# Attention of a two-layer encoder: probabilities normalised before the value product, values as the stationary factor, head norm over partitions

## Chip, cores and metric

One Trainium2 chip, one core. The metric is the device time of one execution in microseconds. Five engines matter: TensorE (PE; its weight loads are PEld), VectorE (DVE), ScalarE (ACT), GpSimd (POOL), and SyncE (SP), which here issues all transfers. Each runs its own list of instructions in order and waits on semaphores for the others.

## What is computed

Two sequences of 256 tokens of width 1024 go through two layers. Per layer:

```python
qa, ka, va, qb, kb, vb = split(x @ w_in)              # 8 query heads and 2 key/value heads of 64, twice
oa = softmax(rope2d(rms(qa)) @ rope2d(rms(ka)).T / 8) @ va          # kind 0: global
ob = softmax_with_sink(rope1d(qb) @ rope1d(kb).T / 8, band 128) @ vb   # kind 1: window of 128, a sink per head
mix = concat(rms(oa) * out_gain_a, rms(ob) * out_gain_b) @ w_out     # rms over the 512 columns of all heads
x = layer_norm(ALPHA * x + mix)
ffn = (gelu(conv3(x @ w_up[:, :2816])) * (x @ w_up[:, 2816:])) @ w_down
x = layer_norm(ALPHA * x + ffn + sigmoid(x @ w_ple_gate + b) * (p @ w_ple))
```

All is f32. Large products are made of three products of high and low parts in the reduced format fp32r (`product`, L1194). The value product and all transposes run in plain f32.

## The kernel before

TOK is 512: four tiles of 128 tokens (t), two per sequence. Weights stream through eight slots: SP loads one of 512 KB (`load`), ACT rounds it to its high part (`body_hi`, L595), POOL subtracts to get the low part (`body_lo`, L507), TensorE uses it.

The order on TensorE is written out by hand in `pe_plan` (L68). It starts with the input projection for two of three column blocks (win, with the rotations and their transposes, rot), and then goes through 35 steps g of the attention stage. A group is one head of one sequence and kind, 32 a layer (`group`, L349): kind 0 is g below 16, sequence 0 comes first, eight heads each. The step of group g holds, on TensorE: the scores of g (four products of 256 columns, `SC` banks, L1336 and L1338); one part, that is six products of 512 columns, of the third projection block (`win_part`, steps below 14, two parts in each of steps 0 and 1) or of the first half of the output projection (`outa_part`, steps from 16); steps 14 and 15 have none. Then come the transposes of the probabilities of g-2 (`probs_t`, L1348, four) and the values of g-3 (`pv`, L1362). Steps 5, 9, 13, 17 add the transposes of a rotated block (rot), steps 28 and 29 those of p. After step 31 the ple products (`ple`, two banks by turns) fill in, and then follow the second half of the output projection (`outb`), layer norm, gates, the feed-forward part.

The softmax of a group goes from engine to engine. DVE takes the maxima of a row (`maxima`, L966), ACT the exponentials with their sum into `den` (`exps`, L662, after the transposes of g-2 since two buffers `probs` take turns), TensorE transposes the unnormalised exponentials, DVE (even g) or ACT (odd g) copies them into `probs_t` (L975, L673), TensorE multiplies. In `pv` the probabilities are stationary and 64 columns of values move:

```python
ins = pe.matmul(ps[:, OB + qt, h * HD:(h + 1) * HD],
                probs_t[:, g % 2, kb * 256 + qt * P:kb * 256 + (qt + 1) * P],
                vbuf[:, k, 2 * s + kb, h // 4 * HD:(h // 4 + 1) * HD], start=(kb == 0), stop=(kb == 1))
```

So the heads come out with tokens on partitions. After the eight groups of a sequence and kind, DVE takes the reciprocal of all sums (`heads_den`), multiplies the heads by it (`heads_evac`, L999), ACT sums the squares along the row (`o_squares`), POOL takes the root (`o_root`), DVE multiplies by root and gain (`heads_norm`, L1009), TensorE transposes the heads (`heads_t`, L1373, steps 14, 15, 22, 23, 30, 31 and after outb(0)), and ACT and DVE split them into high and low parts (`heads_hi`, `heads_lo`) for the output projection. `outa` on DVE adds the projection to ALPHA * x; `outb` (through `norm_sum`) adds the second half and normalises.

In steps 3, 7, 11, 15 DVE rotates a tile of the third block (`rotate`, L888 to L934, which contains an addition of two SBUF operands, L929), and in 6, 10, 14, 18 it splits the transposed result (`qkt_lo`, L943, L946) after ACT's copy (`qkt_evac`). POOL's low parts of weights come in steps 2, 4, 6, 8, 17, 18, 21, 22, 30, 31. `wait_bank` keeps a transposing step from overwriting a bank that has not been read.

## Time and profile before

| what | value |
|---|---|
| median of 3 runs | 1238.18 us (1238.12 to 1238.91) |
| the profiled execution | 1238.21 us |
| its span | 1236.4 us |
| busy share of the span: PE, PEld | 98%, 82% |
| DVE, ACT, POOL | 44%, 39%, 42% |
| granted TensorE clock, mean | 0.998 of full speed |

A row of an instruction gives its start and its duration. Matmuls overlap: a duration contains the way through the array, and what one costs is read from the distance between two starts. A merged row (x4, x8) gives the first start and the time to the last end. Idle time of an engine counts where something later waits for it.

### The profile page before, as it was taken

To read this page: it belongs to the slowest core of one execution; us is meant where nothing else is said; L and a number is where in the kernel's file an instruction comes from. 1 tells how busy PE (TensorE), PEld (TensorE's weight loads), DVE (VectorE), ACT (ScalarE), POOL (GpSimd) and SP (SyncE) were. 2 spreads that over 40 slices of the span, in tenths; PEclk is the share of its full clock that TensorE was granted. 3 is DMA by queue.
4 is the path that set the end of the run, shared out by engine and by line. 5 is a ranking of instruction groups with operands and counts; after the bars stand their busy time and mean duration, and the time that the engine had idled before them with its cause. 6 is when DMAs were issued, how large, how long until landed. Compare 5 with 4: busy or idle time off the path is not lost.

```text
span 1236.4 us, 17949 instructions
## 1 busy us (share of the span) xinstructions
PE 1211.8 (98%) x6088; PEld 1018.9 (82%) x6088; DVE 545.5 (44%) x994; ACT 480.4 (39%) x855; POOL 518.8 (42%) x277
## 2 busy tenths in 40 slices
PE   7999999999999999999999999999999999999997
PEld 6878888888888888888878889888888888888886
DVE  7887656632211134211488676565222212431107
ACT  3446653344433333323143665523443433332321
POOL 6632324365443444344264322334554444434442
PEclk9999999999999999999999999999999999999999
DMA  6321213334333322223132202313443333322231
GB/s 216 103 72 50 86 35 120 103 109 138 98 97 102 101 89 100 85 86 101 55 105 75 74 24 70 119 54 118 136 119 102 98 89 102 103 69 102 102 102 68
DMA packets 121316, 116.72 MB, mean 94 GB/s; under 512 B 4768, under 2 KB 95904, under 8 KB 121248
## 3 DMA queue, kind: packets, MB, share of 16 engines
q1 hardware_dynamic: 121248, 115.85, 30.3%
q8 instruction: 38, 0.62, 0.2%
q14 instruction: 30, 0.25, 0.1%
HBM read 113.74 MB, written 2.10 MB: 94 GB/s over the span
## 4 chain that ended last, share of the span: by engine, by line
PE 89%; DVE 5%; DVEq 2%; issue 1%; POOL 1%; ACT 1%; DMA 1%; SPq 0%; ACTq 0%
PE ps L1196 26%; PE ps L1197 26%; PE ps L1198 26%; PE ps L1362 4%; PE ps L1348 2%; DVE hbuf L916 1%; PE ps L1336 1%; PE ps L1338 1%; PE ps L1206 1%; POOL w_lo L517 1%; DVE stat L946 1%; PE ps L1373 1%; DMA scratch<-in_ln_b_dram 1%; PE ps L1319 0%; DVE scratch L889 0%
## 5 line engine op out<-in xcount | busy, mean ns | idle before, releaser
L507 POOL TENSOR_TENSOR w_lo<-raw,w_hi 128x1024 fp32r<-128x1024 f32 x192 | 462.1, 2410 | 537.0 <-ACT w_hi L595 536.9
L1196 PE MATMUL ps<-xt_hi,w_hi 128*128 128x512 f32 x704 | 273.9, 389 | 0.0
L1197 PE MATMUL ps<-xt_lo,w_hi 128*128 128x512 f32 x704 | 273.9, 389 | 0.0
L1198 PE MATMUL ps<-xt_hi,w_lo 128*128 128x512 f32 x704 | 273.9, 389 | 0.0
L595 ACT ACTIVATE w_hi<-raw 128x1024 fp32r<-128x1024 f32 x192 | 201.7, 1055 | 130.2 <-PE ps L1198 62.2
L1196 PE MATMUL ps<-w_hi,stat 128*128 128x512 f32 x480 | 187.5, 391 | 0.0
L1198 PE MATMUL ps<-w_hi,stat 128*128 128x512 f32 x480 | 187.1, 390 | 0.0
L1197 PE MATMUL ps<-w_lo,stat 128*128 128x512 f32 x480 | 187.0, 390 | 0.0
L1196 PEld LDWEIGHTS ps<-xt_hi,w_hi 128*128 128x128 f32 x704 | 132.1, 188 | 27.7
L1197 PEld LDWEIGHTS ps<-xt_lo,w_hi 128*128 128x128 f32 x704 | 132.1, 188 | 27.5
L1198 PEld LDWEIGHTS ps<-xt_hi,w_lo 128*128 128x128 f32 x704 | 132.1, 188 | 27.2
L1196 PE MATMUL ps<-w_hi,xt_hi 128*128 128x512 f32 x352 | 140.9, 400 | 3.8 <-POOL w_lo L517 2.9
L1198 PE MATMUL ps<-w_hi,xt_lo 128*128 128x512 f32 x352 | 137.7, 391 | 0.0
L1197 PE MATMUL ps<-w_lo,xt_hi 128*128 128x512 f32 x352 | 137.5, 391 | 0.0
L1064 DVE SCALAR_TENSOR_TENSOR hbuf<-ps,cols,hbuf 128x510 f32 x32 | 24.0, 749 | 188.6 <-ACT hbuf L704 188.6
L1198 PEld LDWEIGHTS ps<-w_hi,stat 128*128 128x128 f32 x480 | 90.1, 188 | 19.1
L1196 PEld LDWEIGHTS ps<-w_hi,stat 128*128 128x128 f32 x480 | 90.1, 188 | 17.5
L1197 PEld LDWEIGHTS ps<-w_lo,stat 128*128 128x128 f32 x480 | 90.1, 188 | 17.3
L662 ACT ACTIVATE scratch<-ps,neg_max 128x256 f32<-128x256 f32 x128 | 59.4, 469 | 85.7 <-PE ps L1348 61.2
L1163 DVE TENSOR_TENSOR stat<-hbuf,stat 128x512 fp32r<-128x512 f32 x32 | 22.2, 693 | 140.1 <-ACT stat L815 140.1
L1196 PEld LDWEIGHTS ps<-w_hi,xt_hi 128*128 128x128 f32 x352 | 66.2, 188 | 18.2 <-POOL w_lo L517 4.3
L1198 PEld LDWEIGHTS ps<-w_hi,xt_lo 128*128 128x128 f32 x352 | 66.1, 188 | 14.3
(117 smaller groups left out, 1341.1 us busy)
## 6 DMA issues: line engine op xcount, KB each, us to landing
raw<-in_w_up_dram SPq DMA_DIRECT2D x88, 512.0 KB, 3.8
raw<-in_w_down_dram SPq DMA_DIRECT2D x44, 512.0 KB, 3.3
raw<-in_w_in_dram SPq DMA_DIRECT2D x26, 512.0 KB, 3.8
raw<-in_w_out_dram SPq DMA_DIRECT2D x16, 512.0 KB, 3.7
raw<-in_w_ple_gate_dram SPq DMA_DIRECT2D x16, 512.0 KB, 3.8
scratch<-in_ln_g_dram SPq DMA_DIRECT2D x5, 512.0 KB, 4.7
scratch<-in_ln_b_dram SPq DMA_DIRECT2D x5, 512.0 KB, 6.6
raw<-in_w_ple_dram SPq DMA_DIRECT2D x4, 512.0 KB, 3.7
```

The costliest lines, as they stand in the source:

```text
L507: pool.tensor_tensor(w_lo[:, n, :], raw[:, n % RAW, :], w_hi[:, n, :].bitcast(F32), ALU.subtract).then_inc(w_split.sem, 1)
L517: pool.tensor_tensor(w_lo[:, s, :], first_raw(s), w_hi[:, s, :].bitcast(F32), ALU.subtract).then_inc(w_split.sem, 1)
L595: act.activation(w_hi[:, n, :], raw[:, n % RAW, :], ACT.Copy).then_inc(w_hi_done.sem, 1)
L662: ins = act.activation(probs[:, g % 2, qt * 256:(qt + 1) * 256], ps[:, SC + g % 2, qt * 256:(qt + 1) * 256], ACT.Exp, bias=neg_max[:, kind ...
L916: dve.tensor_tensor(out[:, 256:512], t1[:, 256:512], t2[:, 256:512], ALU.add)
L1064: dve.scalar_tensor_tensor(out=d[:, :, 1:], in0=g[:, :, 0:SEQ - 1], scalar=conv_w[:, 0, bass.ds(j, 1)], in1=d[:, :, 1:], op0=ALU.mult, op1 ...
L1163: dve.tensor_tensor(s_lo[:, 6 + v % 2, :], hbuf[:, bass.ds(i * 8 + v, 1), :].rearrange("p a n -> p (a n)"), s_hi[:, 6 + v % 2, :].bitcast( ...
L1196: pe.matmul(out, a[0], b[0], start=first, stop=False)
L1197: pe.matmul(out, a[0], b[1], start=False, stop=False)
L1198: return pe.matmul(out, a[1], b[0], start=False, stop=last)
L1348: ins = pe.transpose(ps[:, TRB + u % 2, kb * 256 + qt * P:kb * 256 + (qt + 1) * P], probs[:, g % 2, qt * 256 + kb * P:qt * 256 + (kb + 1) ...
L1362: ins = pe.matmul(ps[:, OB + qt, h * HD:(h + 1) * HD], probs_t[:, g % 2, kb * 256 + qt * P:kb * 256 + (qt + 1) * P], vbuf[:, k, 2 * s + kb ...
```

## The change

The probabilities are normalised before they are transposed. After the exponentials of a group, DVE adds the sink's share (kind 1; ACT computes it per group) and takes the reciprocal of that group's sums (`denominators`), POOL multiplies the 512 columns of probabilities by it in place (`normalise`), and only then TensorE transposes (`p_norm` in place of `exp_done`).

The value product takes two groups at a time, a pair j. The 64 columns of values are stationary, 256 tokens of transposed probabilities move, and the two heads go to partitions 0 to 63 and 64 to 127 of one bank. The result is already transposed. `probs_t` has four buffers. The pair's values stand in even steps from 4 on, ahead of the transposes. ACT squares the result and multiplies it by the gain, which is now a column over partitions (`heads_hi`), DVE makes the low part (`heads_lo`). ACT copies odd groups' probabilities ahead of its exponentials, no longer behind.

The mean square of the heads is taken over partitions: POOL adds two halves of the squares (`squares_sum`), TensorE multiplies them by a column of ones (`sumsq`, after steps 12, 20, 28 and among the ple products), DVE scales (`mean_squares`), POOL takes the root. The root is no longer applied to the heads but to the projection's result, in `outa` and `outb`, and with ALPHA divided out of the sum. The head transposes, the multiplication by reciprocals per eight heads and the norm of the heads go. In the tail each ple product stands ahead of values and transposes of its step.

```diff
@@ -87,21 +87,21 @@
...
+        if g >= GROUPS:
+            steps.append(("ple", 0, g - GROUPS))
+        if g >= 4 and g % 2 == 0:
+            steps.append(("pv", g // 2 - 2))
         if 2 <= g < GROUPS + 2:
             steps.append(("probs_t", g - 2))
-        if g >= GROUPS:
-            steps.append(("ple", 0, g - GROUPS))
-        if g >= 3:
-            steps.append(("pv", g - 3))
+        if g in (12, 20, 28):
+            steps.append(("sumsq", (g - 12) // 8))
...
-        if g in (14, 15, 22, 23, 30, 31):
-            steps.append(("heads_t", (g - 14) // 16, (g - 14) // 8 % 2, g % 2))
...
-    steps += [("ple", 0, 3), ("outb", 0), ("heads_t", 1, 1, 0), ("heads_t", 1, 1, 1), *[("ple", 1, t) for t in range(TT)], ("outb", 1),
+    steps += [("ple", 0, 3), ("outb", 0), ("ple", 1, 0), ("ple", 1, 1), ("sumsq", 3), ("ple", 1, 2), ("ple", 1, 3), ("outb", 1),
...
+        sink_e = sb("sink_e", [P, 2, 2])
+        oss = sb("oss", [P, 2, TT])
+        o_gain = sb("o_gain", [P, 2, 4])
+        ones = sb("ones", [P, 1])
+        zero = sb("zero", [P, 1])
...
+        def pair(j):
+
+            return j // 8, j // 4 % 2, j % 4
+
+        def head_bank(j):
+            return ps[:, OB + j % 2, 0:256]
...
                             sp.dma_start(o_gain[:, i, :],
-                                         bcast(v[bass.ds(layer, 1)].rearrange("a n -> (a n)"))).then_inc(o_gain_landed.sem, 16)
+                                         v[bass.ds(layer, 1)].rearrange("a (b p) -> p (a b)", p=P),
+                                         allow_slow_non_contiguous=True).then_inc(o_gain_landed.sem, 16)
...
+                def normalise(g):
+
+                    kind, s, h = group(g)
+                    pool.wait_ge(den_done.sem, den_done.at(layer, g + 1))
+                    rows = probs[:, g % 2, :].rearrange("p (q n) -> p q n", q=2)
+                    pool.tensor_tensor(rows, rows, den[:, kind, s, :, h].unsqueeze(2).to_broadcast([P, 2, 256]),
+                                       ALU.mult).then_inc(p_norm.sem, 1)
+
+                def squares_sum(n):
+
+                    pool.wait_ge(o_sq.sem, o_sq.at(layer, 4 * n + 4))
+                    pool.tensor_tensor(o_squares[:, 0, :], o_squares[:, 0, :], o_squares[:, 1, :],
+                                       ALU.add).then_inc(o_sq_sum.sem, 1)
+
+                def o_root(n):
+                    pool.wait_ge(o_ss.sem, o_ss.at(layer, n + 1))
+                    r = oss[:, n // 2, 2 * (n % 2):2 * (n % 2) + 2]
+                    pool.tensor_tensor(r, r, half_neg[:, 0:2], ALU.pow).then_inc(o_rstd.sem, 1)
...
+                for g in range(GROUPS):
+                    if g in (11, 19, 27):
+                        squares_sum((g - 11) // 8)
+                    normalise(g)
...
+                    if g in (13, 21, 29):
+                        o_root((g - 13) // 8)
+                squares_sum(3)
                 body_lo(22)
+                o_root(3)
...
+                    if kind:
+                        act.activation(sink_e[:, g % 2, :], neg_max[:, 1, s, :, h], ACT.Exp,
+                                       bias=sinks[:, h:h + 1], scale=1.0).then_inc(sink_exp.sem, 1)
                     if g >= 2:
...
+                    if g >= 4:
+                        act.wait_ge(pv_done.sem, pv_done.at(layer, g // 2 - 1))
+                    act.activation(probs_t[:, g % 4, :], ps[:, TRB + u % 2, :], ACT.Copy).then_inc(pt_act.sem, 1)
+
+                def heads_hi(j):
+
+                    kind, s, b = pair(j)
+                    act.wait_ge(pv_done.sem, pv_done.at(layer, j + 1))
+                    if j >= 4 and b == 0:
+                        act.wait_ge(tr_full.sem, tr_full.at(layer, TR["sumsq", j // 4 - 1] + 1))
+                    act.activation(o_squares[:, b // 2, b % 2 * 256:(b % 2 + 1) * 256], head_bank(j), ACT.Square).then_inc(o_sq.sem, 1)
+                    if j == 0:
+                        act.wait_ge(o_gain_landed.sem, o_gain_landed.at(layer, 32))
+                    act.activation(s_hi[:, 4 * kind + b, s * SEQ:(s + 1) * SEQ], head_bank(j), ACT.Identity,
+                                   bias=zero[:, :], scale=o_gain[:, kind, b:b + 1]).then_inc(ot_hi.sem, 1)
...
+                    if 2 <= g < GROUPS + 2 and g % 2:
+                        probs_evac(g - 2)
                     if g < GROUPS:
                         exps(g)
-                    if 2 <= g < GROUPS + 2 and g % 2:
-                        probs_evac(g - 2)
+                    if g >= 4 and g % 2 == 0:
+                        heads_hi(g // 2 - 2)
...
                     if kind:
-                        dve.tensor_tensor(sink_e[:, :, :], neg_max[:, 1, s, :, :],
-                                          sinks[:, :].unsqueeze(1).to_broadcast([P, 2, HEADS]), ALU.add).then_inc(sink_in.sem, 1)
-                        dve.wait_ge(sink_exp.sem, sink_exp.at(layer, s + 1))
-                        dve.tensor_tensor(d, d, sink_e[:, :, :], ALU.add)
+                        dve.wait_ge(sink_exp.sem, sink_exp.at(layer, g - 15))
+                        for qt in range(2):
+                            dve.tensor_scalar(d[:, qt:qt + 1], d[:, qt:qt + 1], sink_e[:, g % 2, qt:qt + 1], None, ALU.add)
                         dve.drain()
-                    dve.reciprocal(d, d)
-                    dve.drain()
-
...
+                def heads_lo(j):
+
+                    kind, s, b = pair(j)
+                    at = (4 * kind + b, slice(s * SEQ, (s + 1) * SEQ))
+                    dve.wait_ge(ot_hi.sem, ot_hi.at(layer, j + 1))
+                    dve.scalar_tensor_tensor(out=s_lo[:, at[0], at[1]], in0=head_bank(j), scalar=o_gain[:, kind, b:b + 1],
+                                             in1=s_hi[:, at[0], at[1]].bitcast(F32), op0=ALU.mult,
+                                             op1=ALU.subtract).then_inc(ot_split.sem, 1)
+
+                def mean_squares(n):
+
+                    u = TR["sumsq", n]
+                    dve.wait_ge(tr_full.sem, tr_full.at(layer, u + 1))
+                    dve.tensor_scalar(oss[:, n // 2, 2 * (n % 2):2 * (n % 2) + 2], ps[:, TRB + u % 2, 0:2], ALPHA ** 2 / 512,
+                                      ALPHA ** 2 * LN_EPS, ALU.mult, ALU.add).then_inc(o_ss.sem, 1)
...
+                    if n == 0 and t % 2 == 0:
+                        dve.wait_ge(o_rstd.sem, o_rstd.at(layer, t // 2 + 1))
                     xs = x[:, t, n * 512:(n + 1) * 512]
-                    dve.scalar_tensor_tensor(out=xs, in0=xs, scalar=ALPHA, in1=ps[:, n, :], op0=ALU.mult,
+                    dve.scalar_tensor_tensor(out=xs, in0=ps[:, n, :], scalar=oss[:, 0, t:t + 1], in1=xs, op0=ALU.mult,
                                              op1=ALU.add).then_inc(outa_free.sem, 1)
...
+                    if heads:
+                        dve.wait_ge(o_rstd.sem, o_rstd.at(layer, 3 + t // 2))
+                        dve.scalar_tensor_tensor(out=banks, in0=banks, scalar=oss[:, 1, t:t + 1], in1=x[:, t, :], op0=ALU.mult,
...
+                    if 0 < g <= GROUPS:
+                        denominators(g - 1)
+                    if 16 <= g < 32 and g % 2:
+                        outa(*divmod((g - 16) // 2, 2))
+                    if g >= 5 and g % 2:
+                        heads_lo((g - 5) // 2)
+                    if g in (13, 21, 29):
+                        mean_squares((g - 13) // 8)
...
+                heads_lo(15)
+                outb(0, lambda: mean_squares(3))
...
-                        pe.wait_ge(exp_done.sem, exp_done.at(layer, g + 1))
+                        pe.wait_ge(p_norm.sem, p_norm.at(layer, g + 1))
...
+                        j = step[1]
+                        k, s, b = pair(j)
+                        pe.wait_ge(pt_dve.sem, pt_dve.at(layer, j + 1))
+                        pe.wait_ge(pt_act.sem, pt_act.at(layer, j + 1))
+                        if j < 2:
...
+                        else:
+                            pe.wait_ge(ot_split.sem, ot_split.at(layer, j - 1))
+                        for kb in range(2):
+                            for odd in range(2):
+                                ins = pe.matmul(head_bank(j)[HD * odd:HD * odd + HD, :],
+                                                vbuf[:, k, 2 * s + kb, b // 2 * HD:(b // 2 + 1) * HD],
+                                                probs_t[:, (2 * j + odd) % 4, kb * 256:(kb + 1) * 256],
+                                                start=(kb == 0), stop=(kb == 1), skip_group_check=True)
+                        ins.then_inc(pv_done.sem, 1)
...
+                        n = step[1]
+                        u = TR[step]
+                        pe.wait_ge(o_sq_sum.sem, o_sq_sum.at(layer, n + 1))
+                        wait_bank(u)
                         for qt in range(2):
-                            for kb in range(2):
-                                ins = pe.matmul(ps[:, OB + qt, h * HD:(h + 1) * HD],
-                                                probs_t[:, g % 2, kb * 256 + qt * P:kb * 256 + (qt + 1) * P],
-                                                vbuf[:, k, 2 * s + kb, h // 4 * HD:(h // 4 + 1) * HD],
-                                                start=(kb == 0), stop=(kb == 1))
-                        ins.then_inc(pv_done.sem, 1)
...
-                        for b in range(4):
-                            ins = pe.transpose(ps[:, TRB + u % 2, b * P:(b + 1) * P], heads_o[:, qt, b * P:(b + 1) * P], ident[:, :])
+                            for b in range(2):
+                                at = b * 256 + qt * P
+                                ins = pe.matmul(ps[:, TRB + u % 2, qt:qt + 1], o_squares[:, 0, at:at + P], ones[:, :],
+                                                start=(b == 0), stop=(b == 1))
                         ins.then_inc(tr_full.sem, 1)
                     elif kind == "outa_part":
                         t, r = divmod(step[1], 4)
                         n, q = divmod(r, 2)
                         if r == 0:
-                            pe.wait_ge(ot_split.sem, ot_split.at(layer, t + 1))
+                            pe.wait_ge(ot_split.sem, ot_split.at(layer, 4 * (t // 2) + 4))
...
-                        pe.wait_ge(ot_split.sem, ot_split.at(layer, 4 + t + 1))
+                        pe.wait_ge(ot_split.sem, ot_split.at(layer, 8 + 4 * (t // 2) + 4))
...
                         elif t == 1:
-                            pe.wait_ge(o_evac.sem, o_evac.at(layer, 8))
+                            pe.wait_ge(ot_split.sem, ot_split.at(layer, 16))
```

## Rows read from the trace of the kernel before

**Rows 1.** The page, busy us, share of the span and instructions of TensorE
```profile
PE 1211.8 (98%) x6088; PEld 1018.9 (82%) x6088; DVE 545.5 (44%) x994; ACT 480.4 (39%) x855; POOL 518.8 (42%) x277
```

**Rows 2.** Stretches, layer 0: us, busy (x) PE PEld DVE ACT POOL, clock, DMA
```profile
77.70:117.00 39.30, 39.23 (x272) 35.45 (x272) 28.12 (x80) 24.50 (x80) 10.95 (x8) 1.00 0.17 55
...
117.00:123.00 6.00, 4.38 (x39) 4.15 (x38) 4.90 (x15) 3.65 (x14) 0.00 (x0) 1.00 0.01 1
...
176.00:186.50 10.50, 10.09 (x69) 8.91 (x68) 3.74 (x8) 4.81 (x12) 3.36 (x2) 1.00 0.32 101
```

**Rows 3.** Instructions in order of time, TensorE, one step: start us, us, instruction
```profile
152.41 1.00 PE L1362 MATMUL ps<-hbuf,scratch 128*128 128x64 f32 x8
...
153.22 0.36 PE L1336 MATMUL ps<-k_split,stat 128*128 128x256 f32 x1
...
153.42 0.28 PE L1338 MATMUL ps<-k_split,stat 128*128 128x256 f32 x1
...
153.54 0.28 PE L1336 MATMUL ps<-k_split,stat 128*128 128x256 f32 x1
...
153.78 0.39 PE L1196 MATMUL ps<-w_hi,stat 128*128 128x512 f32 x1
...
154.01 0.39 PE L1197 MATMUL ps<-w_lo,stat 128*128 128x512 f32 x1
...
155.16 0.60 PE L1348 MATMUL ps<-ident,scratch 128*128 128x128 f32 x4
...
155.60 1.00 PE L1362 MATMUL ps<-hbuf,scratch 128*128 128x64 f32 x8
```

**Rows 4.** The same view, the softmax chain of one step
```profile
162.81 0.36 PE L1336 MATMUL ps<-k_split,stat 128*128 128x256 f32 x1
...
163.72 0.49 DVE L966 CUSTOM_DVE_ANT_0 ps<-ps,masks,neg_sinks 128x256 f32<-128x256 f32 x1 [1.13 <-PE ps L1338]
...
164.54 0.14 DVE L966 DVE_READ_ACCUMULATOR2_ANT neg_max<- 128x1 f32 x1
...
164.75 0.60 PE L1348 MATMUL ps<-ident,scratch 128*128 128x128 f32 x4
...
165.39 0.47 ACT L662 ACTIVATE scratch<-ps,neg_max 128x256 f32<-128x256 f32 x1 [1.69 <-PE ps L1348]
...
166.21 0.20 ACT L662 ACTIVATION_READ_ACCUMULATOR scratch<-ps,neg_max 128x1 f32 x1
```

**Rows 5.** DMA issues: tile and source, count, size, median us to landing
```profile
sinks<-in_sink_dram SPq DMA_DIRECT2D x2, 4.0 KB, 5.9
```

**Rows 6.** Groups by shape: count | busy us, mean ns | idle before, releaser
```profile
L507 POOL TENSOR_TENSOR w_lo<-raw,w_hi 128x1024 fp32r<-128x1024 f32 x192 | 462.1, 2410 | 537.0 <-ACT w_hi L595 536.9
...
L988 DVE RECIPROCAL den<-den 128x16 f32<-128x16 f32 x8 | 2.0, 248 | 0.3
...
L650 ACT ACTIVATE k_split<-ps 128x256 fp32r<-128x256 f32 x16 | 6.2, 388 | 0.0
```

**Rows 7.** Instructions in order of time, tail of layer 0
```profile
177.07 0.59 ACT L673 ACTIVATE scratch<-ps 128x512 f32<-128x512 f32 x1
...
177.54 1.06 ACT L595 ACTIVATE w_hi<-raw 128x1024 fp32r<-128x1024 f32 x1
...
177.81 0.63 PE L1348 MATMUL ps<-ident,scratch 128*128 128x128 f32 x4 [0.41 <-ACT scratch L673]
...
181.76 0.59 ACT L693 ACTIVATE hbuf<-ps 128x512 f32<-128x512 f32 x1
```

**Rows 8.** The same view, the rotation beside POOL and alone
```profile
94.68 2.38 POOL L507 TENSOR_TENSOR w_lo<-raw,w_hi 128x1024 fp32r<-128x1024 f32 x1 [3.86 <-ACT w_hi L595]
...
96.08 1.25 DVE L929 TENSOR_TENSOR hbuf<-scratch 128x256 f32<-128x256 f32 x1
...
110.67 0.43 DVE L929 TENSOR_TENSOR hbuf<-scratch 128x256 f32<-128x256 f32 x1
```

**Rows 9.** The same view, step 14: the split of a rotated q
```profile
118.57 0.86 DVE L946 TENSOR_TENSOR stat<-ps,stat 64x256 fp32r<-64x256 f32 x2
```

More of the change, by code:

```diff
@@ L490, in _ @@
             pool.memset(half_neg[:, :], -0.5)
-            pool.memset(ln_eps[:, :], LN_EPS)
+            pool.memset(ones[:, :], 1.0)
+            pool.memset(zero[:, :], 0.0)
             pool.drain()
@@ L530, in body_lo @@
                     lo(s % SLOTS, w_hi_done.at(layer, s - AHEAD + 1))
-                def o_root(kind, s):
-                    for qt in range(2):
-                        n = kind * 4 + s * 2 + qt
-                        pool.wait_ge(o_ss.sem, o_ss.at(layer, n + 1))
-                        pool.tensor_tensor(oss[:, qt:qt + 1], oss[:, qt:qt + 1], ln_eps[:, :], ALU.add)
-                        pool.drain()
-                        pool.tensor_tensor(oss[:, qt:qt + 1], oss[:, qt:qt + 1], half_neg[:, 0:1],
-                                           ALU.pow).then_inc(o_rstd.sem, 1)
+                def normalise(g):
[12 more added lines that the diff above has]
+                    pool.tensor_tensor(r, r, half_neg[:, 0:2], ALU.pow).then_inc(o_rstd.sem, 1)
                 for c in range(2):
@@ L982, in heads_den, with denominators @@
+                    dve.tensor_copy(probs_t[:, g % 4, :], ps[:, TRB + u % 2, :]).then_inc(pt_dve.sem, 1)
+                def denominators(g):
+                    kind, s, h = group(g)
+                    d = den[:, kind, s, :, h]
+                    dve.wait_ge(exp_done.sem, exp_done.at(layer, g + 1))
                     if kind:
-                        dve.tensor_tensor(sink_e[:, :, :], neg_max[:, 1, s, :, :],
-                                          sinks[:, :].unsqueeze(1).to_broadcast([P, 2, HEADS]), ALU.add).then_inc(sink_in.sem, 1)
@@ L1004, in heads_norm @@
-                def heads_norm(kind, s):
-                    if kind == 0 and s == 0:
-                        dve.wait_ge(o_gain_landed.sem, o_gain_landed.at(layer, 32))
-                    for qt in range(2):
-                        dve.wait_ge(o_rstd.sem, o_rstd.at(layer, kind * 4 + s * 2 + qt + 1))
-                        dve.scalar_tensor_tensor(out=heads_o[:, qt, :], in0=heads_o[:, qt, :], scalar=oss[:, qt:qt + 1],
-                                                 in1=o_gain[:, kind, :], op0=ALU.mult, op1=ALU.mult).then_inc(o_norm.sem, 1)
@@ L1038, in outb @@
                     wait_outb(dve, layer, t)
-                    norm_sum(t, OUTB_BANK[t], ln_rstd.at(layer, t + 1), norm_landed.at(layer, 32), outb_free, between)
+                    norm_sum(t, OUTB_BANK[t], ln_rstd.at(layer, t + 1), norm_landed.at(layer, 32), outb_free, between, True)
                 def gate_sum(n, t):
```

160 lines of the change are left out of this document (38 added, 122 removed).

## The prediction

> **What bounds the kernel now.** I read four views. The busy shares come first: TensorE works 1211.8 us of the 1236.4 us span [rows 1], so an edit pays only if it shortens TensorE's queue or removes a wait in it. The stretches show where waits are left: while steps run smoothly TensorE lacks 0.07 us of 39.30, at steps 14 and 15 it lacks 1.62 of 6.00, in the tail 0.41 of 10.50 [rows 2]. The instructions in order of time give one step [rows 3]: scores 153.22 to 153.78 = 0.56, part (six 512-column products) 1.38, four transposes 0.44, weighted values 0.81 (152.41 to 153.22). That is 3.19 us a step, 32 steps a layer, two layers. The last view is the softmax chain beside it [rows 4]: scores start at 162.81, maxima run 163.72 to 164.68 (0.91 and 1.87 after), the transposes of group g-2 start at 164.75, the exponentials of g start 0.64 later and take 1.02 (to 166.41). So it is the transposes that release the exponentials, 0.71 after the maxima are ready, and the other engines wait for TensorE.
>
> **The part that the change is named for.** Two groups' values cost 1.62 now. After, a pair has four products, each issued as two instructions as now (the x8 for four products [rows 3]), with 256 moving columns each. Their price is not in the trace. The lower bound is 0.12, the spacing of 256-column products in the reduced format (153.42, 153.54), the upper 0.23, that of 512 columns (153.78, 154.01). I take 0.23: a transpose of plain f32 with 128 columns costs 0.11 (0.44 for four), as much as 256 reduced columns, so f32 costs double a column.
> Eight in a row make 1.84. If the halves overlap, the two instructions of one product still follow each other in the same half, and the next product starts beside the second: one, two, two, two, one, that is five slots, 1.15. Beyond that there are two switches of the array's use. The nearest row is the switch from f32 to the reduced format: the first score product takes 0.20 (153.22 to 153.42) where the next takes 0.12, so 0.08 each; the lower end is 0. The upper end empties the array: a product of 512 columns is 0.40 long and the next starts 0.23 behind it, so a tail of about 0.16, plus 0.11 for a load that nothing covers, 0.27. A gain below nothing has no source here. I take 0.08: 1.15 + 0.16 = 1.31 a pair. 32 pairs x (1.31 - 1.62) = **-9.9 us**, between -22 (four slots, no switch) and +7 (1.84, no switch).
> A rule of the Trainium skill speaks against it: the page TensorEngine Tiling (Array Packing), section Key Properties, says that changing the tiling mode drains TensorE. No row shows such a change; by the upper end above, a pair would be 1.15 + 0.54 = 1.69, the part +2 us and the sum below about 1257.
>
> **What it moves without cost.** Eight head transposes per sequence and kind (0.88) become eight instructions that load squares and multiply by ones, at 0.11 a load, 0.88: nothing. The gain vectors come as 4-byte pieces instead of rows; the smallest load here, 4 KB of sinks, lands in 5.9 us [rows 5]. SP issues them ahead of weight slot 8, and they are first read behind the first pair's values, most of a stage later, so I take 0; the upper end is one more such landing, 5.9 a layer, if slot 8 comes late behind them. The new waits of values for the split of two pairs before, and of the sums into x for the root (finished from squares of step 10, read at 17), are met steps ahead; behind them on DVE stand the copies, which have until the next step.
>
> **The longer chain.** Transposes of g waited for the exponentials of g; now DVE's reciprocal (0.25 [rows 6]; for the second kind two small additions more) and a POOL product of 512 columns come between: 1.2, half of the 2.41 that L507 takes for 1024 [rows 6]. So 1.6 with the hand-overs. Queued behind POOL's product are the weights' low parts (2.4 each), behind DVE's reciprocal the copies and rotations; TensorE waits for both. I step it through with the durations above; X is 1.31. An even step is now 0.56 + 1.38 + X + 0.44 = 3.69, an odd one 2.38, and TensorE reaches the transposes of an even g at 6.7 + 2X after step g begins, while POOL ends at about 5.8 + X. That is 2 us of slack: smooth steps stay TensorE's. Four places do not:
>
> (a) *Tail.* In step 31 the transposes of 29 end at 2.38. The next item is now the first ple product, which waits for the exponentials of 31. ACT copies 29's probabilities first (2.58 to 3.05), computes the sink (0.2, by ACT's smallest instruction [rows 4]), then 3.25 to 4.27. TensorE stands 2.0; before, values and head transposes stood here and it waited 0.41 [rows 7]. Next, ple(0,2) needs ACT's copy of ple(0,0) (0.59 [rows 7]), which follows the copy of 31 (0.47, 177.07 to 177.54 [rows 7]), which follows the transposes of 31: 0.2 (0.64 less 0.44) + 0.47 + 0.6 + 0.1 = 1.4. Last, ple(0,3) needs the copy of ple(0,1), which is queued behind both readings of the last pair, 0.39 each by the 256-column copy [rows 6]: 0.2 + 0.78 + 0.6 + 0.1 = 1.7. The sum is 5.1 less 0.4, 4.7 a layer, **+9.4**. TensorE's order after it has nothing to give back.
>
> (b) *Rotation at 3, 7, 11, 15.* Counted from the start of step 6: its transposes (of 4) start at 1.94 + X, its exponentials run 3.9 to 4.9. Step 7 starts at 3.69, DVE's maxima of 7 run 4.6 to 5.6, its reciprocal of 6 ends at 5.9, POOL's product at 7.2, the low part of a weight then runs to 9.6. The rotation's addition of two SBUF operands falls into it. It takes 0.43 alone and 1.25 while POOL works: it starts at 96.08 and ends 97.33, after POOL's 97.06 [rows 8]. So the rotation ends at 10.5, the maxima of 8 at 11.4, the reciprocal of 7 at 11.7, POOL's product of 7 at 13.0. TensorE wants it at 6.07 + 3.69 + 1.94 = 11.7: it waits 1.3. The same at 3; at 11 and 15 no weight lies there, 0.3 and 0. 2.9 a layer, **+5.8** (0 if the addition slips ahead of POOL).
>
> (c) *Steps 14 and 15* have no part. TensorE waited there for the split of a rotated q (118.57 to 119.43 [rows 9]). That stays ahead of DVE's reciprocal of 13: in step 13 the transposes start at 1.94, the copy ends 1.11 after, the exponentials 1.02 after that, 4.1; the step is 2.82 long with the rotation's transposes. So they end 1.3 into step 14, ACT's three copies of 0.39 run to 2.4, DVE's splits (0.43 and 0.86) to 3.7, reciprocal 4.0, POOL 5.3; TensorE wants it at 0.56 + X + 0.44 + 0.56 = 2.9. It waits 2.5 instead of 1.6: **+1.8** for both layers.
>
> (d) *Steps 17 to 19.* Two low parts of weights and the sum of squares (1.2) share POOL with three products: 0.8 a layer, **+1.6**.
>
> Sum: -9.9 + 9.4 + 5.8 + 1.8 + 1.6 = +8.7. Against the profiled execution's 1238.21 (span 1236.4 and 1.8 around it; the median is 1238.18) that is 1246.9. Of (b) and (d), 7.4 together, I take three quarters, since a late TensorE lends each following step slack: -1.9. **1245.**
>
> **Rivals.** *The halves overlap freely and POOL keeps up:* X between 0.92 and 1.15, -15 to -22; of the waits (a) and (c) stay, 11.2, and little else: 1227 to 1235, say 1231. For it: 2 us of slack in smooth steps. Against: the tail's waits don't depend on X. The Trainium skill, TensorE: Matmul & The Clock Gate, section Measured speedup vs the span model, has three column tiles at 2.38 times the rate of one; by that two would give 1.84 / 1.59 = 1.16, near the five slots, and no row here shows any.
> *The halves pay nothing:* one mechanism, TensorE's array. Either products run one after another (1.84, +7, with switches up to +12) or it is emptied at each switch (1.69, +2). With longer steps the other waits are 13 to 15: 1255 to 1263, say 1258. It decides from X = 1.62 on, where values cost as before. For it: no row has two products at once. This is also the case in which the change doesn't do what it says.
> *A draw:* X near 1.2 and half of the waits, -13 + 13: 1236 to 1241.
>
> **How the numbers follow.** Forecast 1245 (own range 1241 to 1251): 0.36. First rival 0.25, second 0.25, draw 0.14. A measurement can tell about 0.2%, 2.5 us. Faster by more: nearly all of the first rival, a little of the draw, 0.26. Within: most of the draw, 0.14. Slower: 0.60. The range 1229 to 1261 leaves out a third of either rival, about 2 in 10.
>
> **What would show it.** The values' instructions at a spacing near 0.23 with pairs starting together show overlap; the pair's stretch from the end of the part to the transposes gives X. Tail waits of 2.0, 1.4 and 1.7 in front of ple products, on ACT, show (a); waits of the transposes for POOL's product at 9, 5 and 15 show (b) and (c). TensorE's transposes waiting for POOL in smooth steps would prove the chain costed too low; a POOL product far over 1.2 us would do that. No waits in the tail, or X below 1, would make the forecast wrong on the fast side. The granted clock, 1.00 or the 2.4 GHz level in these stretches with their waits [rows 2], should stay; if it fell in the tail, that would add to it.

## The result, and the profile after

The changed kernel takes 1253.69 us (median; 1252.79 to 1256.80) against 1238.55 for the kernel before beside it: ratio 1.0123, interval 1.0101 to 1.0145. The forecast was 1245, +6.8 us, slower; measured are +15.1. The sign is right; the size was forecast at a little under half of what it is. The profiled execution, the slowest of the four, took 1256.80; its span is 1255.0 (1236.4 before).

The page of the changed kernel, busy shares and the chain that ended last:

```profile
PE 1207.1 (96%) x5832; PEld 983.3 (78%) x5832; DVE 548.1 (44%) x1098; ACT 490.4 (39%) x899; POOL 588.2 (47%) x326
...
PE 77%; issue 10%; POOL 9%; ACT 1%; DVE 1%; DVEq 1%; DMA 1%; POOLq 0%; SPq 0%; ACTq 0%
```

TensorE has less to do than before [rows 1] in a longer span. All of the difference lies in the attention stage. The stretches below run from the first scores of a layer to the first transposes of the norm behind the projection (us, then busy us and instruction count of PE, PEld, DVE, ACT, POOL, then granted clock and DMA), first of the kernel before, both layers:

```profile
69.36:209.61 140.25, 136.80 (x884) 121.19 (x885) 93.69 (x244) 74.88 (x215) 43.50 (x34) 1.00 0.24 74
674.16:814.45 140.29, 136.83 (x885) 121.22 (x886) 93.73 (x244) 74.87 (x215) 43.54 (x34) 1.00 0.24 74
```

The same of the changed kernel:

```profile
69.46:219.97 150.51, 135.70 (x756) 103.80 (x757) 94.81 (x296) 79.82 (x237) 78.14 (x58) 0.95 0.22 68
684.56:833.30 148.74, 133.92 (x756) 102.85 (x757) 94.95 (x296) 79.85 (x237) 78.19 (x58) 0.97 0.22 69
```

They are 10.3 and 8.5 us longer, which makes up the 18.6 between the spans. The last column but two differs as well: the granted clock, 1.00 before, is 0.95 and 0.97. Parts of layer 0 answer to [rows 2]:

```profile
119.00:127.00 8.00, 5.99 (x31) 4.13 (x31) 5.59 (x20) 3.54 (x14) 3.76 (x4) 0.79 0.01 2
127.00:142.80 15.80, 12.07 (x76) 8.82 (x75) 10.53 (x38) 11.10 (x35) 9.16 (x7) 1.00 0.14 35
142.80:149.70 6.90, 6.90 (x27) 6.21 (x28) 2.52 (x10) 1.57 (x5) 1.86 (x2) 0.51 0.47 151
151.00:181.00 30.00, 28.50 (x183) 21.74 (x183) 20.80 (x80) 18.87 (x63) 16.55 (x14) 1.00 0.12 36
181.00:196.00 15.00, 10.25 (x49) 6.63 (x48) 3.65 (x13) 7.32 (x17) 7.85 (x5) 0.89 0.26 82
```

Three stretches run partly at half clock, 1.2 GHz, and each lies behind a long wait. In order of time on TensorE (start, duration; in brackets the idle time ahead and who ended it), one row of the changed kernel for each of the longer waits (steps 5, 9, 15, 19, 20, 29, three in the tail), and between them a smooth pair of steps (151.08 to 158.29):

```profile
88.85 0.66 PE L1346 MATMUL ps<-ident,scratch 128*128 128x128 f32 x4 [0.49 <-POOL scratch L549]
...
102.03 0.66 PE L1346 MATMUL ps<-ident,scratch 128*128 128x128 f32 x4 [0.58 <-POOL scratch L549]
...
121.09 0.66 PE L1346 MATMUL ps<-ident,scratch 128*128 128x128 f32 x4 [2.01 <-POOL scratch L549]
...
135.78 0.66 PE L1346 MATMUL ps<-ident,scratch 128*128 128x128 f32 x4 [0.96 <-POOL scratch L549]
...
142.67 1.78 PE L1373 MATMUL ps<-ones,hbuf 128*128 128x1 f32 x8 [2.77 <-POOL hbuf L555]
...
151.08 1.08 PE L1360 MATMUL ps<-late,hbuf 128*64 128x256 f32 x8
152.10 0.66 PE L1346 MATMUL ps<-ident,scratch 128*128 128x128 f32 x4
152.51 0.37 PE L1334 MATMUL ps<-k_split,stat 128*128 128x256 f32 x1
...
158.29 0.37 PE L1334 MATMUL ps<-k_split,stat 128*128 128x256 f32 x1
...
174.87 0.63 PE L1346 MATMUL ps<-ident,scratch 128*128 128x128 f32 x4 [1.50 <-DVE oss L1018]
...
183.95 0.77 PE L1194 MATMUL ps<-w_hi,xt_hi 128*128 128x512 f32 x1 [2.15 <-ACT scratch L691]
...
191.64 0.50 PE L1194 MATMUL ps<-w_hi,xt_hi 128*128 128x512 f32 x1 [1.18 <-ACT hbuf L718]
...
195.74 0.50 PE L1194 MATMUL ps<-w_hi,xt_hi 128*128 128x512 f32 x1 [1.43 <-ACT hbuf L718]
```

Answering to [rows 3]: the values of two groups run from 151.08 to 152.10, 1.02, and two steps from 152.51 to 158.29, 5.78, where two took 6.38 before. An undisturbed instruction starts before the one ahead has ended, by 0.06 behind values and by 0.16 to 0.25 elsewhere, so a wait costs that much more than its brackets say: 0.65 and 0.75 in steps 5 and 9, 2.2 in step 15, 1.1 in step 19, 2.9 in step 20, 1.7 in step 29, 2.4, 1.4 and 1.5 in the tail. Steps 3, 7 and 11 lose 0.25, 0.35 and 0.35 in the same sense. Costs in this sense are used below.

### The profile page after: what moved, and what is told of

It is laid out like the page before. It is cut to its first block, busy times and chain, and to the rows that moved or that the text cites. A ratio compares the mean times of both kernels' runs of the same rounds, so it can differ in the third digit from the quotient of the medians.

```text
span 1255.0 us, 17796 instructions
## 1 busy us (share of the span) xinstructions
PE 1207.1 (96%) x5832; PEld 983.3 (78%) x5832; DVE 548.1 (44%) x1098; ACT 490.4 (39%) x899; POOL 588.2 (47%) x326
## 4 chain that ended last, share of the span: by engine, by line
PE 77%; issue 10%; POOL 9%; ACT 1%; DVE 1%; DVEq 1%; DMA 1%; POOLq 0%; SPq 0%; ACTq 0%
PE ps L1194 24%; PE ps L1196 24%; PE ps L1195 24%; POOL w_lo L519 5%; POOL scratch L549 2%; PE ps L1360 1%; PE ps L1346 1%; PE ps L1204 1%; POOL w_lo L529 1%; DMA x<-in_x_prompt_dram 1%; POOL rqk L570 1%; PE ps L1373 1%; PE ps L1334 0%; PE ps L1336 0%; POOL hbuf L555 0%
## 5 line engine op out<-in xcount | busy, mean ns | idle before, releaser
L549 POOL TENSOR_TENSOR scratch<-scratch,den 128x512 f32<-128x512 f32 x64 | 66.8, 1043 | 104.2 <-DVE den L1003 104.2
```

Of the source, the lines that this page charges most:

```text
L549: pool.tensor_tensor(rows, rows, den[:, kind, s, :, h].unsqueeze(2).to_broadcast([P, 2, 256]), ALU.mult).then_inc(p_norm.sem, 1)
```

## Experiments

Two readings of the traces were to be told apart. Mine: the waits that the longer chain and the new orders make add up with the clock's falls, and each can be undone alone. The rival: POOL, or the chain of exponentials, is the bound, and a wait that is taken away comes back elsewhere. In each expectation, theory 1 follows the first reading and theory 2 the other, or a rival of that run's own. Times are medians; ratios are against the kernel before, run beside them (1238.15 to 1239.17).

### The clock alone

In e1 TensorE multiplies constants while it would wait (ahead of ple(0,0), of the transposes of 13 and of the sums in step 20), in banks that nobody reads at that time:

```diff
+        if g == GROUPS:
+            steps.append(("fill", 10, 0, "outa", 7))
...
+        if g == 15:
+            steps.append(("fill", 9, 0, "win", 11))
...
+        if g == 20:
+            steps.append(("fill", 12, 1, "outa", 2))
...
+                        for _ in range(count):
+                            pe.matmul(ps[:, bank, :], ident_b[:, :], masks[:, :, :].rearrange("p a n -> p (a n)"),
+                                      start=True, stop=True)
```

> The changed kernel with work of no use put into three waits of TensorE: 9 products of 512 columns ahead of the transposes of group 13 (step 15, wait 2.2 us), 12 ahead of the sums of squares of step 20 (wait 2.9), 10 ahead of the first ple product (wait 2.4); each block is a little shorter than its wait, so nothing is asked for later. Theory 1, the clock is a term of its own: after each of these waits the granted clock stands at half for 3.4 to 6.8 us, in the profiled execution 23.9 us in all, which costs half of that, 11.9. With the waits filled it stays at 1.00 and the time falls by 9 to 12, to about 1243. Theory 2, the low clock falls into stretches in which POOL's chain is behind anyway and sets the pace: the clock stays up and the time doesn't move, 1252 to 1255.

Measured 1246.40, ratio 1.0067 (1.0050 to 1.0084): 7.3 less than the changed kernel, and in the profiled executions 11.2 of span (1243.8). The stretch of a layer, as above, layer 0 and 1:

```profile
69.15:213.53 144.38, 136.02 (x784) 102.11 (x788) 94.82 (x296) 79.95 (x237) 78.28 (x58) 1.00 0.22 72
677.81:822.17 144.36, 136.02 (x784) 102.10 (x788) 94.75 (x296) 79.95 (x237) 78.27 (x58) 1.00 0.22 72
```

Work of no use makes the kernel faster: theory 1. Against 150.51 and 148.74 the clock cost 6.1 and 4.4 us in the profiled execution. The other executions of the changed kernel have a higher mean clock (0.992 or 0.993 against 0.989 in the profiled one), hence the smaller step in the medians; and 0.8 more than in the changed kernel lies outside the span (2.6 around it in the profiled execution, 1.8 there). Hence 1246 where 1243 was expected.

### The price of values

e4 turns the two loops of `pv` round:

```diff
-                        for kb in range(2):
-                            for odd in range(2):
+                        for odd in range(2):
+                            for kb in range(2):
```

> The changed kernel with the four products of a pair ordered by head, both key blocks of one head, then both of the other, in place of by key block. In the changed kernel's trace the two halves' products start 7 ns apart, four starts at 0.216 us each. Theory 1: what runs side by side are neighbours in the list, so here only the products in the middle meet: seven starts, 1.5 + 0.15 against 1.01 a pair, 32 pairs, +20: 1274. Theory 2: a half works through its own products whatever the order in the list: no change, 1253. As the forecast had costed the order of the changed kernel (one, two, two, two, one), this order would be seven slots, too.

Measured 1251.43, ratio 1.0107 (1.0090 to 1.0124): not slower. The pair still takes 1.02 (151.86 to 152.88):

```profile
151.86 1.09 PE L1360 MATMUL ps<-late,hbuf 128*64 128x256 f32 x8
152.88 0.66 PE L1346 MATMUL ps<-ident,scratch 128*128 128x128 f32 x4
```

Theory 2: order in the list doesn't matter, the halves go side by side. The step of the forecast that made five slots of it is wrong, and the four slots that it had kept as the lower end hold. The 2.3 less goes with a higher clock (mean 0.992 to 0.994 against 0.989 to 0.993). The stretch of a layer, layer 0 and 1:

```profile
69.16:213.61 144.45, 129.64 (x756) 99.53 (x757) 94.76 (x296) 79.95 (x237) 78.23 (x58) 1.00 0.22 72
677.92:826.92 149.00, 134.17 (x756) 103.18 (x757) 94.87 (x296) 79.96 (x237) 78.25 (x58) 0.97 0.21 69
```

The same waits stand in both layers (2.2, 2.9 and 2.4 in steps 15, 20 and the tail), but in layer 0 the clock stayed up, and the stretch is what the filled kernel takes. So in that layer the clock alone, with the waits as they were, was worth 6 us.

e8 takes the overlap away:

```diff
-                                ins = pe.matmul(head_bank(j)[HD * odd:HD * odd + HD, :],
+                                half = odd if j < 2 else j // 2 % 2
+                                ins = pe.matmul(head_bank(j)[HD * half:HD * half + HD, :],
```

> The changed kernel with both heads of a pair written to the same half of the array's columns, from the third pair of a layer on (28 of 32 pairs; two heads' results fall on each other). What is measured is the price of values without overlap. Theory 1: the four starts of 0.216 us a pair become eight, 1.01 us grow by 0.86 to 1.87, dearer than the 1.62 of the kernel before: 28 x 0.86 = +24, less what longer steps take from the waits (1 to 3): 1275. Theory 2: the starts of two products 7 ns apart are an artefact of the record and the halves don't save time: 1253.

Measured 1267.61, ratio 1.0234 (1.0217 to 1.0251). A pair in one half:

```profile
157.33 1.94 PE L1361 MATMUL ps<-late,hbuf 128*64 128x256 f32 x8
159.20 0.66 PE L1346 MATMUL ps<-ident,scratch 128*128 128x128 f32 x4
```

1.87, as expected, against 1.02: eight starts of 0.21 in place of four, and some 0.16 for the ends in both. So the overlap is real and worth 0.85 a pair, 28 x 0.85 = 23.8. Of this 9.9 came back, more than the 1 to 3 I had allowed: longer steps shrink the waits (the 2.2 of step 15 to 1.3, the 1.1 of step 19 to 0.3, the 2.9 of step 20 to 2.1), and the clock is low for less time (10.2 us of the two stages in the profiled executions, 23.9 in the changed kernel).

### The longer chain

e7 takes the product out:

```diff
-                    pool.tensor_tensor(rows, rows, den[:, kind, s, :, h].unsqueeze(2).to_broadcast([P, 2, 256]),
-                                       ALU.mult).then_inc(p_norm.sem, 1)
+                    pool.sem_inc(p_norm.sem, 1)
```

> The changed kernel without POOL's product: the division by the softmax denominators is left out, the signal to TensorE is given at once after the reciprocal. Theory 1: the longer chain makes the waits in steps 3 to 11 (2.2 a layer), the difference in step 15 (2.2 to about 1.1, what the split of the rotated tile leaves) and step 19 (1.1), and one of the 2.9 in step 20, since the low part ahead of the addition starts earlier; the tail's 2.4, 1.4, 1.6 and step 29's 1.7 stay, as they have nothing to do with it. 2 x 5.4 = -11, with one or two of the falls of the clock gone: 1238 to 1243. Theory 2: POOL's product hides behind the exponentials' wait for the transposes and costs no more than 1 us a layer: 1251.

Measured 1240.85, ratio 1.0019 (1.0008 to 1.0030). TensorE's waits, in total us, times, longest, here:

```profile
PE ps L1193 <- ACT hbuf L717: 5.2, 4, 1.4
PE ps L1193 <- ACT scratch L690: 4.3, 2, 2.2
PE ps L1372 <- POOL hbuf L554: 4.0, 2, 2.0
...
PE ps L1345 <- DVE oss L1017: 3.0, 2, 1.5
...
PE ps L1345 <- POOLq L549: 1.9, 2, 1.0
```

And in the changed kernel:

```profile
PE ps L1346 <- POOL scratch L549: 8.9, 12, 2.0
PE ps L1373 <- POOL hbuf L555: 5.5, 2, 2.8
PE ps L1194 <- ACT hbuf L718: 5.2, 4, 1.4
PE ps L1194 <- ACT scratch L691: 4.3, 2, 2.2
...
PE ps L1346 <- DVE oss L1018: 3.0, 2, 1.5
```

Of the twelve waits for the product two are left, those of step 15, at half their length; the waits of the tail and of step 29 stay to the tenth. Theory 1.

e5 moves the reciprocal:

```diff
+                    if 0 < g <= GROUPS:
+                        denominators(g - 1)
                     if g == 2:
                         qkt_lo(1, 3)
                     if g in (6, 10, 14, 18):
                         qkt_lo(2, (g - 6) // 4)
-                    if 0 < g <= GROUPS:
-                        denominators(g - 1)
```

> The changed kernel with one move in DVE's list: the reciprocal of a group's sums stands ahead of the split of a rotated tile (steps 2, 6, 10, 14, 18), no longer behind it. Theory 1: in step 15 and in step 19 TensorE waits because POOL's product gets its reciprocal late, behind 1.3 us of splits. In step 19 the wait of 1.1 goes; in step 15 the 2.2 shrinks to about 1.1, since the transposes there also need the bank of the rotated tile, which the splits free. 2 x 2.2 = -4.4, and up to -3.4 of clock behind step 15: 1246 to 1249. Theory 2: ACT is the late one (its copies and exponentials); the waits keep their length, 1252 to 1254.

Measured 1242.53, ratio 1.0031 (1.0019 to 1.0042), below what theory 1 gave. Step 15 now waits for the split of the rotated tile, at a cost of 1.0:

```profile
119.29 0.30 PE L1346 MATMUL ps<-ident,scratch 128*128 128x128 f32 x1 [0.81 <-DVE stat L962]
```

The wait of step 19 is gone, that of step 20 is 0.7 shorter, and the 0.35 of steps 7 and 11 went where steps 5 and 9 now wait 1.0 and 1.1. In the profiled execution the clock no longer falls behind step 15, and it is low for 10.2 us in place of 23.9; that is about the size of the rest.

e6 moves four low parts on POOL by a step:

```diff
-                    if g in (2, 4, 6, 8):
-                        body_lo(12 + (g - 2) // 2)
+                    if g in (3, 5, 7, 9):
+                        body_lo(12 + (g - 3) // 2)
```

> The changed kernel with POOL's four low parts of weights in the first half one step later, behind the products of groups 3, 5, 7, 9 in place of 2, 4, 6, 8. Theory 1 (the forecast's): in steps 3, 7 and 11 the rotation's addition on DVE runs against POOL and takes 1.25 in place of 0.43, the reciprocal comes late, and the transposes wait two steps on. With the low parts elsewhere the waits in steps 5, 7, 9, 11 (0.65, 0.35, 0.75, 0.35) go to nearly nothing: 2 x 1.5 to 2.0, 1250. Theory 2: the waits come from the length of the chain with the rotation in it, whatever POOL does beside it: same time, 1253.

Measured 1252.45, ratio 1.0114 (1.0097 to 1.0130). The waits of steps 5, 7 and 9 are gone, as theory 1 says; that of 11 stays at 0.37, and a new one of 0.9 stands at the first sums of squares, because POOL's list is now late there. POOL's instructions of this kernel:

```profile
107.57 2.39 POOL L519 TENSOR_TENSOR w_lo<-raw,w_hi 128x1024 fp32r<-128x1024 f32 x1
109.91 1.23 POOL L549 TENSOR_TENSOR scratch<-scratch,den 128x512 f32<-128x512 f32 x1
111.11 1.44 POOL L555 TENSOR_TENSOR hbuf<-hbuf 128x512 f32<-128x512 f32 x1
```

The last low part pushes the addition of squares (111.11 to 112.55) past the time at which TensorE asks for it. The waits say that the cause is right; the 1.2 us of the medians are within the spread of the changed kernel's executions and say nothing by themselves.

### The sums of squares and the tail

e2, the core of the edit (the squares of a sequence alternate between two buffers):

```diff
-        if g in (12, 20, 28):
+        if g in (12, 22, 30):
             steps.append(("sumsq", (g - 12) // 8))
...
-        o_squares = hbuf[:, 8:10, :]
+        o_squares = hbuf[:, 8:12, :]
...
-                    if g in (11, 19, 27):
+                    if g in (11, 20, 28):
                         squares_sum((g - 11) // 8)
```

> The changed kernel with the second and third sum of squares two steps later (POOL's addition ahead of its product of groups 20 and 28, TensorE's columns of ones after steps 22 and 30) and a second buffer for the squares. Theory 1: TensorE's wait of 2.9 in step 20 is there only because the addition stands behind the low part of a weight on POOL; it goes, and with it the 6.8 us at half clock behind it: 2 x (2.9 + 3.4) = -12.6. The wait of 1.7 in step 29 (bank of the sums, freed by DVE's scaling, which is late in DVE's list) turns into one of about 1.2 in front of the second transposes of p, whose bank is freed even later in that list: -1. About 1240. Theory 2: POOL itself is the bound in steps 17 to 22 (three products, two low parts, the addition), so the wait moves to the next product for which the transposes wait: no more than -3 to -5, about 1250.

Measured 1243.56, ratio 1.0040 (1.0026 to 1.0055). The wait of step 20 and the low clock behind it are gone. POOL's addition, put ahead of the product of 20, makes a wait of 0.9 in step 22, and step 29 waits 1.66 as before, in front of the transposes of p and not the 1.2 expected. Theory 1, with a little of theory 2.

e3, two edits in the tail:

```diff
-                            pe.wait_ge(exp_done.sem, exp_done.at(layer, GROUPS))
+                            pe.wait_ge(exp_done.sem, exp_done.at(layer, GROUPS - 1 + i))
...
+                    if g in (33, 34):
+                        ple_evac(0, g - 33)
                     if 2 <= g < GROUPS + 2 and g % 2:
                         probs_evac(g - 2)
...
-                    if g in (33, 34):
-                        ple_evac(0, g - 33)
```

> The changed kernel with two edits in the tail: the first ple product waits for the exponentials of group 30, whose bank it writes, no longer for those of 31; and ACT copies ple(0,0) and ple(0,1) ahead of the probabilities of 31 and the last pair's readings. Theory 1: the three waits in front of ple products (2.4, 1.4, 1.6) go: 2 x (5.3 - 0.4) = -9.8, and -1.7 where the clock fell after the first: 1242 to 1244. Theory 2: the tail is as long as the chain of group 31 is; its product on POOL ends at 186.0, behind a weight's low part, so the waits come back in front of the transposes of 31, 1 to 2 us a layer: 1246 to 1250.

Measured 1242.19, ratio 1.0038 (1.0025 to 1.0051). All three waits are gone and none has come back, so theory 2 falls.

### All of it together

e9 has the edits of e2, e3 and e5, and in DVE's list the split of p stands ahead of its other work in steps 29 and 30:

```diff
-                    if 16 <= g < 32 and g % 2:
-                        outa(*divmod((g - 16) // 2, 2))
-                    if g >= 5 and g % 2:
-                        heads_lo((g - 5) // 2)
-                    if g in (13, 21, 29):
-                        mean_squares((g - 13) // 8)
                     if g in (29, 30):
                         k = g - 29
...
+                    if 16 <= g < 32 and g % 2:
+                        outa(*divmod((g - 16) // 2, 2))
+                    if g >= 5 and g % 2:
+                        heads_lo((g - 5) // 2)
+                    if g in (13, 23, 31):
+                        mean_squares((g - 13) // 8)
```

> The changed kernel with the late sums of squares, the tail's two edits and the reciprocal ahead of the splits together, and DVE's split of p ahead of its other work in steps 29 and 30; POOL's low parts stay where they are. Theory 1 (waits and clock are the whole loss): a layer of the changed kernel without a fall of the clock takes 144.4 from the first scores to the first transposes of the norm; off go 2.9 - 0.9 in steps 20 and 22, 4.9 in the tail, 1.7 in step 29, 1.2 in step 15, 1.1 in step 19: 133.5 against 140.3 before. That is -13.6 against before, less what the clock still does: 1224 to 1229. Theory 2: with the waits gone one by one the next late engine (POOL in steps 17 to 22, ACT in the tail) holds TensorE as long: no less than 1235.

Measured 1222.92, ratio 0.9869 (0.9854 to 0.9884), a little below what theory 1 gave. e10 puts POOL's additions of squares back to their places, lets TensorE take the first sums after step 13, and has, in the lists of POOL and DVE:

```diff
+                    if g in (3, 5, 7, 9):
+                        body_lo(12 + (g - 3) // 2)
+                    if g in (17, 19, 21, 23):
+                        body_lo(16 + (g - 17) // 2)
...
+                    if g in (14, 23, 31):
+                        mean_squares((g - 13) // 8)
                     if 0 < g <= GROUPS:
                         denominators(g - 1)
```

> The same with POOL's list rearranged, too: low parts behind the products of 3, 5, 7, 9 and 17, 19, 21, 23, the additions of squares where the changed kernel has them; TensorE takes the first sums after step 13, and DVE scales the sums right behind its maxima. Theory 1: the waits of steps 5 to 11 (2.0 a layer) and the 0.9 of step 22 go as well: 2 x 2.9 less than e9, 1218 to 1222, and no stretch at half clock except after step 15 at most. Theory 2: the low parts only change places, and the transposes of even steps wait for POOL instead: as e9.

Measured 1217.80, ratio 0.9827 (0.9814 to 0.9841), at the lower end of theory 1. The stretch of a layer in the last one, layer 0 and 1:

```profile
69.68:199.41 129.73, 127.50 (x757) 99.66 (x758) 90.76 (x296) 79.98 (x237) 78.13 (x58) 1.00 0.26 80
663.82:793.52 129.70, 127.47 (x757) 99.64 (x758) 90.78 (x296) 79.99 (x237) 78.15 (x58) 1.00 0.24 80
```

10.5 less than before, of which 9.6 are the values (below). POOL has as much to do as in the changed kernel (78.1 of 129.7), so it was not its load that held TensorE, but the order in the lists, POOL's and the others'. Theory 1 in both.

## Why the prediction was right in sign and wrong in size

Both layers together, us; measured values are from the profiled execution.

| step of the prediction | forecast | measured |
|---|---|---|
| values | -9.9 | 32 x (5.78 - 6.38) = -19.2 |
| sums of squares for head transposes | 0 | 8 x (0.82 - 2 x 0.37) = +0.6 |
| (a) tail | +9.4 | 2 x (2.4 + 1.4 + 1.5 - 0.6) = +9.4 |
| (b) rotations | +5.8 | 2 x (0.65 + 0.75 + 0.25 + 2 x 0.35) = +4.7 |
| (c) steps 14 and 15 | +1.8 | 2 x (2.17 - 1.95) = +0.4 |
| (d) steps 17 to 19, squares | +1.6 | 2 x (1.12 + 2.93 - 0.30) = +7.5 |
| discount on (b) and (d) | -1.9 | none |
| step 29, bank of the sums | not seen | 2 x 1.7 = +3.3 |
| clock | 0 | 6.1 + 4.4 = +10.5 |
| sum | +6.8 | +17.2 of 18.6 |

The 0.37, 1.95, 0.6 and 0.30 are what the kernel before spent at the same places (a step of head transposes; the waits of steps 14 and 15, of the tail and of step 19). The missing 1.4 I can't place.

*The clock* is the step that failed. I had written that it should stay at 1.00, on the strength of the stretch of steps 14 and 15, where TensorE lacked 1.62 of 6.00 at full clock [rows 2]. But that idle time came in two pieces, 1.06 and 0.56, in the kernel before:

```profile
119.58 0.30 PE L1373 MATMUL ps<-ident,heads_o 128*128 128x128 f32 x1 [1.06 <-DVE stat L946]
...
122.52 0.30 PE L1373 MATMUL ps<-ident,heads_o 128*128 128x128 f32 x1 [0.56 <-DVE stat L1016]
```

The waits behind which the clock fell are single ones of 2.2 to 2.9, and my own sum already had one of 2.0 and one of 2.5 in it. With the clock held up by filled waits the kernel takes 1246.40, +8.3 against the kernel before, where the forecast was +6.8. That the rest of the sum came out so near is luck: the values are 9.3 cheaper than forecast, (d) and step 29 together 9.2 dearer, and these two errors cancel.

*Values.* Forecast 1.31 a pair, measured 1.02. The term that was wrong is the five slots: I let the two instructions of one product follow each other while the other half idled. In the records of single instructions the two halves start 7 ns apart (13 ns in e4, whatever the order in the list), in four slots of 0.21. The 0.16 for the two switches was right. The Trainium skill, TensorEngine Tiling (Array Packing), section Key Properties, says that tiles load weights and multiply in parallel, which the trace bears out (0.85 a pair). Of the drain at a mode switch, named in the same section, the rows show no more than the 0.16 for both switches, not the 0.54 that I had set beside it.

*(a)* was right in place, cause and size: costs of 2.4, 1.4 and 1.5 for 2.0, 1.4 and 1.7. e3 shows that the first was no need of the data: ple(0,0) waited for the exponentials of 31 and writes the bank of 30.

*(b)* was right in cause for steps 5 and 9 and twice too large there: 0.65 and 0.75 for 1.3 each. Stepped through, POOL's product of 7 was to end 13.0 after the start of step 6; it ended at 12.3 (89.69 to 101.97), and TensorE asked for it at 11.6, as forecast. The rotation's two additions beside POOL's low part are even slower than [rows 8] had one of them, the second in step 3 and the first in step 7 of the changed kernel:

```profile
84.19 2.59 DVE L947 TENSOR_TENSOR hbuf<-scratch 128x256 f32<-128x256 f32 x1
...
97.54 2.08 DVE L945 TENSOR_TENSOR hbuf<-scratch 128x256 f32<-128x256 f32 x1
```

With the low part elsewhere (e6) they take 0.43 and 0.42 in step 3. POOL's product is shorter than I had it (1.04 for 1.2). The waits of steps 3, 7 and 11, 0.95 together, were not in the forecast, so that the sum of (b) came out nearer than its parts.

*(c)* The reciprocal behind the splits was seen, the wait was 2.2 for 2.5; and the kernel before lost 1.95 there, not the 1.6 that its brackets say.

*(d)* was mis-sized by 5.9. I had counted the addition of squares as load on POOL, 1.2 us in a stretch, and had not asked when TensorE wants its result. TensorE's sums stand in front of the scores of the next step, and on POOL the addition stood behind a low part of 2.36 (139.04 to 141.40), so the whole queue stopped for 2.9:

```profile
139.04 2.36 POOL L519 TENSOR_TENSOR w_lo<-raw,w_hi 128x1024 fp32r<-128x1024 f32 x1
141.35 1.27 POOL L555 TENSOR_TENSOR hbuf<-hbuf 128x512 f32<-128x512 f32 x1
```

The 1.1 of step 19 is not POOL's load either: it goes when DVE's reciprocal stands ahead of the split (e5). Step 29 is of the same kind: DVE's scaling of the sums frees the bank for the transposes after next and stands behind `outa` and the low part in DVE's list. I had followed the new waits for data, not the `wait_bank` behind the new step.

*Rivals.* The first had the values right (1.02 lies in its 0.92 to 1.15) and the waits wrong. "The halves pay nothing" is what e8 builds: 1267.6. A draw fell with the waits.

## What to carry over

A step moved onto another engine's list is costed by who asks for it next and what stands ahead of it in that list, not by that engine's load: POOL's busy time is the same in the changed kernel and in the fastest version, 36 us apart. Every new instruction that writes a shared bank makes a second wait, for its reader, and that one has to be followed, too. When a forecast has long single waits of TensorE in it, give the clock a term of its own beside them: here, with waits of 2.2 to 2.9 us, it cost about as much as the waits of the tail, and work put into three of the waits of a layer took it away.

## What was not expected of the hardware

In the attention stage the granted clock fell to half in or behind waits that cost 2.0 us or more (steps 15 and 20, first of the tail), for 3.4 or 6.8 us, and never behind the 1.7 of step 29 or the 1.5 of the tail; once, in e6, it fell at 114.3 with only the 0.9 of the first sums ahead of it (112.60). It doesn't fall each time: with the same waits it fell in layer 1 of e4 and not in layer 0, and over all profiled executions it fell at 24 of the 38 such waits. Outside the stage, TensorE waits 2.1 to 2.2 us for a low part in the input projection in every version, the kernel before among them, and the clock fell behind that wait in e6 to e9 alone; e9:

```profile
21.92 0.50 PE L1195 MATMUL ps<-w_hi,xt_hi 128*128 128x512 f32 x1 [2.15 <-POOL w_lo L529]
...
22.40:26.00 3.60, 3.60 (x10) 2.48 (x9) 3.00 (x6) 0.02 (x1) 3.30 (x2) 0.53 0.67 162
```

What decides it from one execution to the next no run here shows. The executions of the changed kernel spread over 4 us (1252.8 to 1256.8) and those of e3 over 7, and in both the longest has the lowest mean clock; e9 and e10, without such waits in the attention stage, keep within 1. A stretch at half clock costs a little under half of its length: 23.9 us of it cost 10.5 in the profiled execution.
